# Adaptive-norm block with attention, convolution and experts: the first four modulation blocks move from VectorE and TensorE to TensorE alone, in four column groups

### Which function is being tuned?

```python
def reference(...):
    mod = jnp.einsum('bd,de->be', jax.nn.silu(c), w_ada[l]) + b_ada[l]      # c (1, 1024), w_ada (1024, 6144)
    sh1, sc1, g1, sh2, sc2, g2 = [m[:, None, :] for m in jnp.split(mod, 6, axis=-1)]
    h = rms_norm(x, norm1_g[l]) * (1 + sc1) + sh1
    x = x + g1 * hybrid_mixer(h, w_in[l], conv_w[l], ...)                  # h @ w_in (1024 x 5444), conv, top-64 attention, gates, w_o
    h = rms_norm(x, norm2_g[l]) * (1 + sc2) + sh2
    x = x + g2 * routed_moe(h, w_router[l], ...)                           # 32 experts, top 4, d_ff 1024
```

### What does the change do?

Blocks 0 to 3 are no longer multiplied on VectorE. TensorE multiplies all eight chunks of each: the column of silu(c) is repeated over 32 stationary columns, and chunk k writes the 32 partitions of column group 32 * (k % 4), so four groups of partitions hold partial sums of the same row. ScalarE copies all 128 partitions, and `turn_row` sums the four groups with a vector that is 1 at partitions 0, 32, 64 and 96. The biases of blocks 0 to 3 are now loaded as rows, transposed beside c and the gains, and added on VectorE at the end. Row PSUM banks rotate over three, not two; the matmuls that only keep TensorE busy (`keep_clock`) are fewer.

```diff
--- before.py
+++ after.py
@@ -67,8 +67,6 @@
              ADA[8], ("in", "gB0"), ADA[9], ("in", "gB1"), ADA[10], ("conv_out", 0), ADA[11], ("attn_out", 0),
              ("w_o", 0), ("w_o", 1)])
 
-EARLY_K = 5
-
 ADA_HALF = ["xin0", "xin1", "gc0", "gc1", "gb0", "gb1", "ga0", "ga1", "ga2", "ga3", "gB0", "gB1", "gB2", "gB3"]
 ITEM = {item: i for i, item in enumerate(STREAM)}
 JOBS = (["qi", "kiwi", "q0", "q1", "k0", "k1", "v0", "v1", "xin0", "xin1", "gc0", "gc1", "gb0", "gb1", "mod4", "ga0",
@@ -87,7 +85,7 @@
 
 def ada_steps_of(b):
 
-    return EARLY_K * (b + 1) if b < 4 else EARLY_K * 4 + KC * (b - 3)
+    return KC * (b - 3)
 
 
 def hybrid_block(nc, x, c, w_ada, b_ada, norm1_g, w_in, conv_w, q_norm_g, k_norm_g, w_conv_out, w_attn_out, w_o,
@@ -144,7 +142,6 @@
         xinS = ov[:, 10112:11136].rearrange("p (c t) -> p c t", t=T)
         conv_u = ov[:, 11136:12168].rearrange("p (c t) -> p c t", t=T + 2)
 
-        rows = prod[0:28, 0:P]
         ada_bias = prod[32:44, :]
         hT = featT[:, :].rearrange("p (c t) -> p c t", t=T)
         mT = hT
@@ -162,7 +159,8 @@
         bias3 = work[0:96, 3072:4096].bitcast(BF16)
         bias_raw = ov[0:96, 0:2048]
         bias_parts = g2_row[0:96, :].bitcast(BF16)
-        ada_rows = work[0:1, 0:2048].rearrange("p (b n) -> p b n", b=4)
+        ada_rows = work[:, 0:2048].rearrange("p (b n) -> p b n", b=4)
+        rows = work[0:44, 2048:2048 + P]
         part = [modacc[:, 0, :].bitcast(BF16).rearrange("p (i n) -> p i n", i=NT),
                 modacc[:, 1, :].bitcast(BF16).rearrange("p (i n) -> p i n", i=NT),
                 g1_row[:, :].bitcast(BF16).rearrange("p (i n) -> p i n", i=NT)]
@@ -197,6 +195,8 @@
         row_sum = vec[:, 48:52].rearrange("p (b h) -> p b h", b=2)
         top8 = vec[:, 52:60]
         hs = sb("hs", [P, 32])
+        ada_bias_T = hs[:, 0:16]
+        group_row = vec[:, 60:61]
         rt = sb("rt", [P, 64])
         lr = sb("lr", [P, NT, EXPERTS])
         idx8 = sb("idx8", [P, NT, 8], U32)
@@ -211,6 +211,8 @@
         last_landed = sem("last_landed")
         w_used = sem("w_used")
         ada_steps = sem("ada_steps")
+        group_row_ready = sem("group_row_ready")
+        bias_T_out = sem("bias_T_out")
         ada_row_done = sem("ada_row_done")
         ada_row_out = sem("ada_row_out")
         bias_moved = sem("bias_moved")
@@ -339,16 +341,17 @@
             sp.dma_start(rows[0:8, :], c.rearrange("b (k p) -> (b k) p", p=P)).then_inc(rows_in, 16)
             sp.dma_start(rows[8:16, :], norm1_g.rearrange("b (k p) -> (b k) p", p=P)).then_inc(rows_in, 16)
             sp.dma_start(rows[16:28, :], conv_w.rearrange("b j (k p) -> (b j k) p", p=P)).then_inc(rows_in, 16)
+            sp.dma_start(rows[28:44, :], b_ada[:, 0:2 * D].rearrange("b (k p) -> (b k) p", p=P)).then_inc(rows_in, 16)
             sp.dma_start(ada_bias, b_ada.rearrange("b (k n) -> (b k) n", n=BANK)).then_inc(rows_in, 16)
             sp.dma_start(xs[:], x[0].rearrange("(i p) n -> p i n", p=P)).then_inc(x_in, 16)
             for i, (kind, n) in enumerate(STREAM):
                 if i >= FRONT_RING:
 
                     was = STREAM[i - FRONT_RING]
-                    if was[0] == "ada":
+                    if was[0] == "ada" and was[1] < 4:
+                        sp.wait_ge(ada_row_done, was[1] + 1)
+                    elif was[0] == "ada":
                         sp.wait_ge(ada_steps, ada_steps_of(was[1]))
-                        if was[1] < 4:
-                            sp.wait_ge(ada_row_done, was[1] + 1)
                     else:
                         sp.wait_ge(job_done, JOB[LAST_JOB[was]] + 1)
                 if kind == "ada":
@@ -495,11 +498,11 @@
                 act.activation(xn[:, i, :], xs[:, i, :], ACT.Copy, scale=rstd[:, i:i + 1]).then_inc(xn_ready, 1)
             for b in range(4):
                 act.wait_ge(ada_row_done, b + 1)
-                act.activation(ada_rows[:, b, :], ps[0:1, 4 + b % 2, :], ACT.Copy).then_inc(ada_row_out, 1)
+                act.activation(ada_rows[:, b, :], ps[:, 4 + b % 3, :], ACT.Copy).then_inc(ada_row_out, 1)
 
 
             act.wait_ge(xT_done, 1)
-            act.wait_ge(mod1_ready, 1)
+            act.wait_ge(mod1_ready, 2)
             for k in range(4, KC):
                 act.activation(hT[:, k, :], ps[:, k // 2, (k % 2) * T:(k % 2 + 1) * T], ACT.Identity, bias=sh1[:, k:k + 1],
                                scale=a1[:, k:k + 1]).then_inc(hT_act, 1)
@@ -710,9 +713,7 @@
 
                 if lo == 0:
 
-                    if b in (4, 6):
-                        dve.wait_ge(mod_summed, b - 2)
-                    elif b in (8, 10):
+                    if b in (8, 10):
                         dve.wait_ge(job_done, JOB[f"mod{b - 3}"] + 1)
                     wait_landed(dve, ("ada", b))
                 acc = modacc[:, (b // 2) % 2, (b % 2) * BANK:(b % 2 + 1) * BANK]
@@ -724,7 +725,7 @@
                         ins = dve.scalar_tensor_tensor(out=acc, in0=w, scalar=silu_c[:, k:k + 1], in1=acc,
                                                        op0=ALU.mult, op1=ALU.add)
                     ins.then_inc(ada_steps, 1)
-                    dve.wait_ge(ada_steps, (ada_steps_of(b - 1) if b else 0) + k + 1)
+                    dve.wait_ge(ada_steps, ada_steps_of(b - 1) + k + 1)
                     if k == 0:
 
                         acc12 = acc[32:44, :]
@@ -733,8 +734,13 @@
 
 
             dve.memset(conv_u[:, :, 0:2], 0.0)
+            dve.wait_ge(consts, 7)
+
+            dve.tensor_reduce(group_row[:], ident[:].rearrange("p (g r) -> p r g", r=32)[:, 0:1, :], AX_X, ALU.add)\
+               .then_inc(group_row_ready, 1)
             dve.wait_ge(rows_T, 1)
             dve.tensor_copy(small[:, 0:28], ps[:, 7, 0:28]).then_inc(rows_out, 1)
+            dve.tensor_copy(ada_bias_T, ps[:, 7, 28:44]).then_inc(bias_T_out, 1)
             dve.wait_ge(sig_c_done, 1)
             dve.wait_ge(rows_out, 1)
             dve.tensor_tensor(silu_c, small[:, 0:8], sig_c, ALU.mult).then_inc(silu_done, 1)
@@ -743,15 +749,14 @@
             dve.tensor_scalar(ms[:, :], ms[:, :], 1.0 / D, EPS, ALU.mult, ALU.add).then_inc(ms1_done, 1)
             dve.wait_ge(std1_done, 1)
             dve.reciprocal(rstd[:, :], rstd[:, :]).then_inc(rstd1_ready, 1)
-            dve.wait_ge(consts, 7)
-            for b in range(4):
-                ada_block(b, 0, EARLY_K)
-
+
+            dve.wait_ge(bias_T_out, 1)
             dve.wait_ge(mod_summed, 4)
-            step(dve.tensor_copy(sh1, ps[:, 7, 32:40]))
-            dve.scalar_tensor_tensor(out=a1, in0=ps[:, 7, 40:48], scalar=1.0, in1=small[:, 8:16], op0=ALU.add,
+            dve.tensor_tensor(sh1, ps[:, 7, 64:72], ada_bias_T[:, 0:8], ALU.add).then_inc(mod1_ready, 1)
+            step(dve.tensor_tensor(a1, ps[:, 7, 72:80], ada_bias_T[:, 8:16], ALU.add))
+            dve.scalar_tensor_tensor(out=a1, in0=a1, scalar=1.0, in1=small[:, 8:16], op0=ALU.add,
                                      op1=ALU.mult).then_inc(mod1_ready, 1)
-            dve.wait_ge(mod1_ready, 1)
+            dve.wait_ge(mod1_ready, 2)
             dve.wait_ge(xT_done, 1)
             for k in range(4):
                 dve.tensor_scalar(hT[:, k, :], ps[:, k // 2, (k % 2) * T:(k % 2 + 1) * T], a1[:, k:k + 1], sh1[:, k:k + 1], ALU.mult,
@@ -1103,8 +1108,8 @@
 
 
             pe.wait_ge(consts, 7)
-            pe.wait_ge(rows_in, 64)
-            pe.transpose(ps[:, 7, 0:28], rows, ident[0:28, 0:28]).then_inc(rows_T, 1)
+            pe.wait_ge(rows_in, 80)
+            pe.transpose(ps[:, 7, 0:44], rows, ident[0:44, 0:44]).then_inc(rows_T, 1)
             pe.wait_ge(xn_ready, 2)
             for k in range(KC):
                 for i in range(NT):
@@ -1119,26 +1124,29 @@
 
                 pe.wait_ge(ada_row_out, b + 1)
                 for k in range(4):
-                    o = 32 + 4 * b + k
-                    ins = pe.matmul(ps[:, 7, o:o + 1], ada_rows[:, b, k * P:(k + 1) * P], ones[0:1, 0:1], start=True,
+                    o = 64 + 4 * b + k
+                    ins = pe.matmul(ps[:, 7, o:o + 1], ada_rows[:, b, k * P:(k + 1) * P], group_row[:], start=True,
                                     stop=True)
                 ins.then_inc(mod_summed, 1)
 
             for b in range(4):
                 wait_landed(pe, ("ada", b))
-                for k in range(EARLY_K, KC):
-                    pe.matmul(ps[0:1, 4 + b % 2, :], silu_c[:, k:k + 1], slot(("ada", b))[:, k * BANK:(k + 1) * BANK],
-                              start=(k == EARLY_K), stop=False)
+                if b == 3:
+                    pe.wait_ge(ada_row_out, 1)
+                for k in range(KC):
+
+                    g = 32 * (k % 4)
+                    ins = pe.matmul(ps[g:g + 32, 4 + b % 3, :], silu_c[:, k:k + 1].broadcast_to([P, 32]),
+                                    slot(("ada", b))[:, k * BANK:(k + 1) * BANK], start=(k < 4), stop=(k >= 4),
+                                    skip_group_check=True)
```

(10 more changed lines are left out.)

### Where does the old version spend its time?

One profiled execution on the slowest core, in us unless ns is written; L12 is line 12 of the kernel. 1 busy time (PEld: TensorE's weight loads), 2 busy tenths in 40 slices (PEclk: granted clock), 3 DMA queues, 4 the chain that ended last, 5 costly groups with the idle time before them and its releaser, 6 DMA issues.

```text
span 1338.9 us, 17492 instructions
## 1 busy us (share of the span) xinstructions
PE 1209.8 (90%) x6806; PEld 530.2 (40%) x6811; DVE 327.6 (24%) x648; ACT 144.0 (11%) x274; POOL 42.7 (3%) x33
## 2 busy tenths in 40 slices
PE   5599999988897999798999988999998888989997
PEld 2256878843332333333333333333333232333332
DVE  4745755442110211111111110211111111211111
ACT  2012143021000100000100010100100000000000
POOL 2600000011000000000000000000000000000000
PEclk9799999997798999998999998999999999999999
DMA  9933866783176999996999999999999999999997
GB/s 323 350 135 126 279 231 246 280 332 142 74 254 223 420 418 419 415 371 255 419 419 416 417 417 418 355 372 420 418 419 418 418 419 416 417 417 418 418 418 290
DMA packets 100360, 462.87 MB, mean 346 GB/s; under 512 B 8122, under 2 KB 9174, under 8 KB 67458
## 3 DMA queue, kind: packets, MB, share of 16 engines
q1 hardware_dynamic: 98368, 460.14, 86.2%
q10 hardware_dynamic: 1810, 1.38, 0.3%
q0 software_dynamic: 144, 0.79, 0.2%
HBM read 461.23 MB, written 1.05 MB: 345 GB/s over the span
## 4 chain that ended last, share of the span: by engine, by line
PE 58%; DMA 26%; SPq 7%; DVE 5%; issue 3%; ACT 1%; DVEq 0%; ACTq 0%
DMA ring<-in_w_gate_up 24%; PE ps L1375 22%; PE ps L1403 11%; PE ps L1091 10%; SPq L400 6%; PE ps L1164 3%; PE ps L1342 2%; PE ps L1424 2%; PE ps L1194 2%; DMA ring<-in_w_ada 2%; DVE modacc L724 1%; PE ps L1366 1%; PE ps L1386 1%; ACT work L654 1%; PE ps L1101 1%
## 5 line engine op out<-in xcount | busy, mean ns | idle before, releaser
L1375 PE MATMUL ps<-ring,featT 128*64 128x512 f32 x2224 | 507.5, 604 | 35.4 <-DMA ring<-in_w_gate_up 34.4
L1375 PEld LDWEIGHTS ps<-ring,featT 128*64 128x64 f32 x2224 | 154.4, 138 | 371.7 <-issue 259.5
L1403 PE MATMUL ps<-ring,work 128*64 128x512 f32 x992 | 223.8, 595 | 13.1 <-ACT work L654 13.1
L970 DVE TENSOR_SCALAR featT<-ps 128x512 f32<-128x512 f32 x35 | 24.2, 692 | 533.9 <-PE ps L1375 533.6
L1403 PEld LDWEIGHTS ps<-ring,work 128*64 128x64 f32 x992 | 70.1, 137 | 144.0 <-issue 124.2
L1091 PE MATMUL ps<-featT,ring 128*128 128x256 f32 x480 | 107.1, 381 | 0.0
L650 ACT ACTIVATE featT<-featT 128x512 f32<-128x512 f32 x35 | 22.1, 632 | 780.0 <-DVE featT L970 780.0
L1091 PEld LDWEIGHTS ps<-featT,ring 128*128 128x128 f32 x480 | 90.0, 190 | 14.0 <-issue 1.5
L984 DVE TENSOR_TENSOR work<-ps,g_row 128x512 f32<-128x512 f32 x32 | 22.1, 692 | 264.8 <-PE ps L1403 264.8
L724 DVE SCALAR_TENSOR_TENSOR modacc<-ring,vec,modacc 128x512 f32<-128x512 f32 x72 | 67.5, 937 | 2.3
L1342 PEld LDWEIGHTS ps<-a_row,modacc 128*128 128x128 bf16 x1120 | 50.9, 100 | 38.5 <-issue 30.8
(11 more groups left out here) (200 smaller groups left out, 669.3 us busy)
## 6 DMA issues: line engine op xcount, KB each, us to landing
ring<-in_w_gate_up SPq DMA_DIRECT2D x254, 1024.0 KB, 18.8
ring<-in_w_down SPq DMA_DIRECT2D x123, 1024.0 KB, 22.1
ring<-in_w_ada SPq DMA_DIRECT2D x12, 2048.0 KB, 10.4
ring<-in_w_in SPq DMA_DIRECT2D x10, 2048.0 KB, 8.2
ring<-in_w_o SPq DMA_DIRECT2D x2, 2048.0 KB, 10.9
ov<-in_w_down SPq DMA_DIRECT2D x4, 1024.0 KB, 12.0
ring<-in_w_conv_out SPq DMA_DIRECT2D x1, 2048.0 KB, 7.8
ring<-in_w_attn_out SPq DMA_DIRECT2D x1, 2048.0 KB, 8.1
```

Source lines behind the costliest of these rows:

```text
L970: dve.tensor_scalar(glu, ps[:, banks[0], :], LIMIT, None, ALU.min).then_inc(sems["glu_ready"], 1)
L1375: ins = pe.matmul(ps[64 * j:64 * j + 64, bank, :], src[:, k * SLOTS:(k + 1) * SLOTS], w[:, o:o + BANK], start=False, stop=(k == KC - 1), s ...
L1403: ins = pe.matmul(ps[64 * j:64 * j + 64, bank, :], src[:, k * P + half * SLOTS:k * P + (half + 1) * SLOTS], w[:, c % 2, j * BANK:(j + 1) * ...
```

### How long did it take before?

| | |
|---|---|
| three runs | 1343.18, 1336.9, 1344.72 us; median 1343.18 |
| profiled execution | 1340.6 us, span 1338.9 us |
| PE, PEld, DVE busy | 1209.8, 530.2, 327.6 us |
| ACT, POOL busy | 144.0, 42.7 us |
| mean granted TensorE clock | 0.973 |
| DMA | 462.87 MB, mean 346 GB/s |
| 10 to 50 us: DMA | 387, 325, 380, 387 GB/s in four slices of 10 us |
| 120 to 150 us | PE busy 30.00 of 30.00 us, clock 1.00 |
| 150 to 200, 200 to 250 us | PE busy 48.78 and 49.81 us, clock 1.00 |

### Did it help?

Run time went down by 1.6%.

The changed kernel takes 1321.44 us (median of 4; 1315.16 to 1322.75) against 1342.19 us for the kernel before: ratio 0.9842, 95% interval [0.982, 0.9864]. That is 20.8 us less, and 1323 was forecast. The profiled execution took 1322.09 us, span 1320.4.

A forecast was written before the change was run, and what follows sets the result against it. VectorE was taken to bound the kernel where the change acts. From 1343.2 us, 22 came off for the earlier first projection and 1.5 went back for a lowered clock: 1322.7, predicted as 1323, range 1315 to 1334.

The forecast's parts named there:

- the slow chain: VectorE's passes on the third block: about 2.8 us an instruction instead of 0.78 from 30.13, with GpSimd busy beside it.
- The gate is the landing of the fourth block: Modulation blocks: with all 24 VectorE passes gone, the arrival of the fourth block's weights, estimated at 32.5 us, gates.
- Four column groups overlap: TensorE's added matmuls, eight f32 a block: overlapping groups cost 0.11 to 0.15 us a record, about 2.3 us a block.
- that case: Groups not overlapping: a block costs 7 us, first projection slips to about 47, kernel 1328 us; no chance of its own.
- From the closed row to the first projection: Between row and projection: 5.15 us becomes about 6.5, with one more small VectorE instruction and hT made beside busy GpSimd.
- The granted clock: Early TensorE work: a duller TensorE, idle before it, may start at a lowered clock; 1.5 us given back.
- The first projection starts at 41.3 us: First projection on TensorE: starts near 32.5 + 2.3 + 6.5 = 41.3, 22 us earlier.
- The lead carries to the end: Stages behind the first projection: TensorE gapless, its jobs release expert loads, so they move as a whole; gain carries through.
- The way to slower: Long stage behind: less early TensorE work lowers its granted clock, costing 27 us, 1349; slower by over 1% given 0.04.

### Why was the prediction right, and where its terms were off?

The forecast was 1323 us (1315 to 1334), faster by 21; the kernel took 1321.44 against 1342.19.

- **The main cause.** The kernel got faster because its first four modulation blocks no longer pass through VectorE while GpSimd splits the gate-up biases. GpSimd's instructions, 2 to 4 us each, held the VectorE passes up: four passes took 11.31 us where four without GpSimd beside them took 3.11. That it was this and not the number of passes is shown by one run: the kernel before, with only GpSimd's splitting put off until h was made, took 1320.89 us, 19.7 us less than the unchanged kernel beside it, ratio 0.986 [0.9833, 0.9887], against 0.9842 for the change. With the splitting put off in both kernels the change is worth 0.4 us, within the spread. The forecast named GpSimd beside the slow chain, but treated the move to TensorE as what ends it; it did not see that one wait would.
- **The gate is the landing of the fourth block: near, and with a second one beside it.** Forecast 32.5 us. In the two profiles of the changed kernel TensorE did not wait for the fourth block: it started it at 33.4 and 33.5 us, straight from turning the second block's row, late itself because the third block had run at the lower clock (3.64 us). Where TensorE did wait, in three variants of the changed kernel, the block came at 33.2, 33.4 and 34.6.
- **Four column groups overlap: right.** Forecast 2.3 us a block; 1.92 at the full clock, 3.64 at the lower level, where two of the four blocks ran in the first profile. With all chunks in one group a block took 7.05 us and the kernel 1329.68. For that case 1328 had been forecast, which is near by luck: it put the first projection at about 47 us, counting one longer block, while all four queued behind one another and it started at 54.76; the gain was 10.9 us on the kernel before on that chip, not 15.
- **From the closed row to the first projection: mis-sized, and not one number.** Forecast 6.5 us. In the first profile 9.4 us passed (36.96 to 46.33), because the small instruction that makes a1, with two inputs in SBUF, came 0.07 us after a 4.05 us GpSimd subtraction and took 4.00 us; in a second profile of the same kernel it came 0.2 us before the end of the casts ahead of that subtraction, took 0.21 us, and 5.4 us passed (37.0 to 42.38). With one of its inputs in PSUM it took 0.17 us with GpSimd's casts running beside it.
- **The granted clock: 1.5 us forecast, mis-sized.** In the first profile the clock was granted at 0.63 from 24 to 36 us and 0.58 from 43 to 50; the fourth block lost 1.7 us and the first projection 2.3 us (9.44 instead of 7.14). In the second profile the fourth block took 3.47 us and the projection ran at the full clock.
- **The first projection starts at 41.3 us: missed by 5.0 us in one profile (46.33), by 1.1 in the other (42.38).**
- **The lead carries to the end: right.** From the end of the first projection to the router's ranks 239.9 to 240.1 us pass in all eight profiles, so the lead there, 14.8 and 21.1 us in the two profiles, is the one at the end of the first projection. The expert stage, in which nothing was changed, then took 1019.6 and 1020.0 us against 1023.3 before, and 1012.5 to 1023.3 over the profiled variants, shortest where the clock spent least time at its lower level (by an estimate about 33 us of that stage, against 41 to 42 in those of 1019.6 to 1020.2 us and 46 to 49 in those of 1022.7 to 1023.3). So the 20.8 us of the medians are the lead of 15 to 21 us and some microseconds that the expert stage gave and took. The change does not always bring them: with only the making of a1 sent through PSUM the changed kernel's expert stage took 1023.3 us too. Whether it makes them likelier stays open. The forecast gain of 20.5 us (22 less 1.5) was met partly by luck, because a start later than forecast in one profile stood beside a shorter expert stage.
- **The way to slower**, a clock lowered more in the long stage behind by a TensorE with less to do early, did not show: from 120 to 520 us behind the ranks it was granted 0.98 before and after.

### What carries over to other kernels?

Before work is moved off an engine that looks too slow, look at its mean per instruction with and without a neighbour running: here 2.8 us against 0.78 said that one wait on GpSimd would do what a rewrite did. Small VectorE instructions on the critical path are best given one PSUM input, or kept clear of GpSimd, as four microseconds can hang on a tenth of one. A gain at the start of a long chain is worth what it leads by at the last point before an unchanged stage; compare there, and profile the same kernel twice before a difference of a few microseconds is explained.

### What did the runs show of the hardware that was not expected?

- VectorE's block by GpSimd is a matter of who comes first, to a tenth of a microsecond: 4.00 us when it came 0.07 us after a GpSimd subtraction's start, 0.21 us when it came 0.2 us before the end of the casts ahead of it, and, with more busy matmuls on TensorE, 0.30 us when it came 0.28 us before a subtraction's end. Each time it ended 0.01 to 0.02 us after the GpSimd instruction that held it; alone it takes 0.17.
- It also takes a `tensor_scalar` with one input, f32 from SBUF to SBUF: 2.70 us instead of 0.29, to 0.08 us after the end of a 4.06 us GpSimd subtraction. Four `tensor_scalar` with their input in PSUM took 1.90 us with GpSimd busy and without.
- With 15 matmuls that only keep TensorE busy in the wait for the third block, that block's 16 records took 1.92 us instead of 3.64.
- Where the granted clock falls is not the same in two executions of one kernel: 7.14 and 9.44 us for the same 32 records, and an unchanged expert stage between 1012.5 and 1023.3 us.
